# Second-row transposes, low parts and weight splits at the joins of twenty stages placed elsewhere, and the last attention's gate nonlinearity taken out of its copies

### What is the reference?

```python
def swiglu(x, w_gate, w_up, w_down):
    return (jax.nn.silu(x @ w_gate) * (x @ w_up)) @ w_down

# first_block, for each of two layers
f = swiglu(rmsnorm(h, g[0]), ffn_w_gate[i, 0], ffn_w_up[i, 0], ffn_w_down[i, 0])
h = h + 0.5 * rmsnorm(f, g[1])
m = mixer(rmsnorm(h, g[2]))
h = h + rmsnorm(m, g[3])
f = swiglu(rmsnorm(h, g[4]), ffn_w_gate[i, 1], ffn_w_up[i, 1], ffn_w_down[i, 1])
h = h + 0.5 * rmsnorm(f, g[5])
gate = jax.nn.sigmoid(rmsnorm(h, g[6]) @ ple_w_gate[i])
h = h + rmsnorm(gate * (p[i] @ ple_w_proj[i]), g[7])

# second_block: short convolution, then attention with 16 heads of 64 (256 rows are one causal block)
q, k, v, z = jnp.split(rms_norm(h, g) @ w_in, 4, axis=-1)
q = rms_norm(heads(q), q_gain) * (HEAD_DIM ** -0.5)
k = rms_norm(heads(k), k_gain)
p = softmax(q @ k.T - slope * distance)      # causal, per head
y = (p @ v) * jax.nn.silu(z)
h = h + y @ w_out
```

### What was edited?

At the joins of stages TensorE's transposes of second rows come later: the first four after a part of the third slot (after the third slot where the stage before is a gated embedding), and the last four after the third slot (after the fourth there). VectorE makes the second rows' low part of one half right after its product with the gain, and no longer both products first; at the very start it puts the first weight split between products and low parts. ScalarE splits four weight slots and not six ahead of the second rows at the very start; in the embedding's projection two splits stand nearer to the second rows' work. In the last attention the copies of gate columns are plain copies; Silu runs in place over the stored rows of both t, once for each half of the columns; two loads of ScalarE's function table are written out; `mb_turn_y(0, 0)` moves into the last group, and its rounding (`mb_y_hi`) and low part (`mb_y_lo`) to one stage earlier.

```diff
--- before.py
+++ after.py
@@ -289,7 +289,7 @@
         cv = {n: sem("cv_" + n) for n in ("mul", "turned", "flat", "step", "y", "pad")}
         mb = {n: sem("mb_" + n) for n in (
             "sq", "sq_step", "r", "normed", "turned", "flat", "s", "t", "max", "negmax", "exp",
-            "pt", "pt_flat", "o", "recip", "rows", "gated", "y_turned")}
+            "pt", "pt_flat", "o", "recip", "rows", "silu", "gated", "y_turned")}
 
         block = ctx.enter_context(nc.Block())
 
@@ -487,7 +487,7 @@
 
         @block.tensor
         def _(pe):
-            def products(bank, t, n, j, c0, hi, lo, first, last, sign):
+            def products(bank, t, n, j, c0, hi, lo, first, last, sign, between=None):
 
                 pe.wait_ge(lo_made, lin(n + 1, RING, j))
                 rows = slice(t * P, (t + 1) * P)
@@ -497,6 +497,8 @@
                     pe.matmul(bank[:, :], a, wh, start=(first and c == 0), stop=False, skip_group_check=True)
                     pe.matmul(bank[:, :], a, wl, start=False, stop=False, skip_group_check=True)
                     mm = pe.matmul(bank[:, :], b, wh, start=False, stop=(last and c == SC - 1), skip_group_check=True)
+                    if between and c == 0:
+                        between()
                 if sign is not None:
                     mm.then_inc(sign, 1)
 
@@ -520,13 +522,15 @@
                         pe.wait_ge(x_lo_made, 4 * new_x + 2 * t + (2 * s) // per + 1)
                     last = s == per - 1
                     sign = sums_done if last else (slot_used if t == 1 else None)
-                    products(sums[(ph.group0 + m) % BANKS], t, n, j, SC * s, hi, lo, s == 0, last, sign)
+                    products(sums[(ph.group0 + m) % BANKS], t, n, j, SC * s, hi, lo, s == 0, last, sign, hooks.get((s, 0)))
                     if s in hooks:
                         hooks[s]()
 
             def turn_new(b):
 
-                return {1: lambda: turn_h(b, 1, [0]), 2: lambda: turn_h(b, 1, [1])}
+                if boundaries[b].startswith("ple"):
+                    return {2: lambda: turn_h(b, 1, [0]), 3: lambda: turn_h(b, 1, [1])}
+                return {(2, 0): lambda: turn_h(b, 1, [0]), 2: lambda: turn_h(b, 1, [1])}
 
             def turn_h(b, t, parts=range(2)):
 
@@ -899,9 +903,9 @@
 
             yb4 = y_base("moba")
             hooks = {3: lambda: mb_turn(0, 0), 5: lambda: mb_turn(1, 0), 7: lambda: mb_turn(0, 1),
-                     15: lambda: (mb_turn_y(0, 0), mb_stage(7))}
-            hooks.update({8 + k: lambda k=k: mb_stage(k) for k in range(7)})
-            in_proj("moba_in", 9, hooks, {10: {2: lambda: mb_turn(1, 1)}})
+                     }
+            hooks.update({8 + k: lambda k=k: mb_stage(k) for k in range(8)})
+            in_proj("moba_in", 9, hooks, {10: {2: lambda: mb_turn(1, 1)}, 15: {(3, 0): lambda: mb_turn_y(0, 0)}})
             out_proj("moba_out", None, y_hi, y_lo,
                      {0: lambda: pe.wait_ge(y_lo_made, yb4 + 1), 2: lambda: pe.wait_ge(y_lo_made, yb4 + 2),
                       4: lambda: pe.wait_ge(y_lo_made, yb4 + 3), 6: lambda: pe.wait_ge(y_lo_made, yb4 + 4)},
@@ -985,12 +989,14 @@
                     split(split_next[0])
                     split_next[0] += 1
 
-            def x_part(b, t):
+            def x_part(b, t, between=None):
 
                 for q in range(2):
                     act.wait_ge(xg_made, 4 * b + 2 * t + q + 1)
                     act.activation(x_hi[:, 4 * q:4 * q + 4, t * P:(t + 1) * P],
                                    xg[:, q, :].rearrange("p (c t) -> p c t", c=4), ACT.Copy).then_inc(x_hi_made, 1)
+                    if between and q == 0:
+                        between()
 
             def h_squares(b, t):
 
@@ -1037,7 +1043,7 @@
 
             def start(ph, b):
 
-                split_to(ph.slot0 + 6)
+                split_to(ph.slot0 + (6 if b else 4))
                 x_part(b, 1)
                 h_squares(b, 1)
                 split_to(ph.slot0 + 8)
@@ -1148,8 +1154,8 @@
                 split_to(ph.slot0 + 6)
                 for m in range(4):
                     if m == 3:
-
-                        x_part(b, 1)
+                        split_to(ph.slot0 + 7)
+                        x_part(b, 1, lambda: split_to(ph.slot0 + 8))
                         h_squares(b, 1)
 
                     copy_rows(ph, m, work[:, EW_E + (2 * (m % 2) + m // 2) * 512:EW_E + (2 * (m % 2) + m // 2 + 1) * 512],
@@ -1328,6 +1334,10 @@
                     if hd >= 2:
                         act.wait_ge(mb["o"], hd - 1)
                     act.activation(work[:, at + 384:at + 768], mb_p_bank(hd)[:, 0:384], ACT.Copy).then_inc(mb["pt_flat"], 1)
+                if k == 6:
+                    mb_y_hi(0, 0)
+                if k in (0, 5):
+                    act.preload_act_table_set("natural_log_exp_and_others")
                 for hd in range(2 * k, 2 * k + 2) if k < MH // 2 else ():
                     sm = soft[:, 6 * (hd % 8):6 * (hd % 8) + 6]
                     at = MW_HEAD + (hd % 2) * 768
@@ -1338,6 +1348,11 @@
                         cols = slice(at, at + P) if t == 0 else slice(at + P, at + 384)
                         act.activation(work[:, cols], work[:, cols], ACT.Exp, scale=MDH ** -0.5, bias=sm[:, t:t + 1],
                                        accum_out=sm[:, 2 + t:3 + t]).then_inc(mb["exp"], 1)
+
+            def mb_silu(half):
+
+                act.wait_ge(act_read, ph.act0 + 14 + 2 * half)
+                act.activation(work[:, MW_Z:MW_Z + 1024], work[:, MW_Z:MW_Z + 1024], ACT.Silu).then_inc(mb["silu"], 1)
 
             def mb_y_hi(half, i):
                 act.wait_ge(mb["y_turned"], 2 * half + i + 1)
@@ -1356,9 +1371,9 @@
                     if half:
                         act.wait_ge(mb["gated"], t + 1)
                     dst = work[:, MW_Z + t * 512:MW_Z + (t + 1) * 512]
-                if m == 15:
-                    mb_y_hi(0, 0)
-                copy_rows(ph, m, dst, ACT.Silu if i == 3 else ACT.Copy)
+                copy_rows(ph, m, dst)
+                if m == 13:
+                    mb_silu(0)
                 if m in (1, 3, 5):
                     split_to(ph.slot0 + 2 * m + 10)
                 if m in (3, 5, 7):
@@ -1372,6 +1387,7 @@
                     if m == 9:
                         mb_flat(1, 1)
                     split_to(min(ph.slot0 + 24 + 2 * (m - 8), SLOTS - 4))
+            mb_silu(1)
             mb_y_hi(0, 1)
             mb_stage(8)
             split_to(SLOTS - 2)
@@ -1398,19 +1414,36 @@
                     split(split_next[0])
                     split_next[0] += 1
 
-            def x_part(b, t):
+            def x_part(b, t, between=None):
 
                 gain = pre_gain[boundaries[b]]
-                for q in range(2):
+
+                def scaled(q):
                     dve.wait_ge(h_turned, 4 * b + 2 * t + q + 1)
                     dve.tensor_tensor(xg[:, q, :].rearrange("p (c t) -> p c t", c=4),
                                       turn[2 * t + q][:, :].rearrange("p (c t) -> p c t", c=4),
                                       gain[:, 4 * q:4 * q + 4].unsqueeze(2).to_broadcast([P, 4, P]), ALU.mult).then_inc(xg_made, 1)
-                for q in range(2):
+
+                def low(q):
                     dve.wait_ge(x_hi_made, 4 * b + 2 * t + q + 1)
                     dve.tensor_tensor(x_lo[:, 4 * q:4 * q + 4, t * P:(t + 1) * P],
                                       xg[:, q, :].rearrange("p (c t) -> p c t", c=4),
                                       x_hi[:, 4 * q:4 * q + 4, t * P:(t + 1) * P].bitcast(F32), ALU.subtract).then_inc(x_lo_made, 1)
+
+                if t == 0:
+                    scaled(0)
+                    scaled(1)
+                    if between:
+                        between()
+                    low(0)
+                    low(1)
+                else:
+                    scaled(0)
+                    low(0)
+                    if between:
+                        between()
+                    scaled(1)
+                    low(1)
 
             def gain_rows(name, t):
 
@@ -1541,7 +1574,7 @@
             dve.wait_ge(gains_turned, 1)
             dve.tensor_copy(gains_a[:, :], turn[2][:, 0:P]).then_inc(gains_made, 1)
             dve.wait_ge(gains_made, 1)
-            x_part(0, 0)
+            x_part(0, 0, lambda: split_to(1))
             split_to(4)
             ffn(0, 0)
 
@@ -1640,7 +1673,7 @@
                 ph = PHASES[f"ple_proj{layer}"]
                 name = f"ple_gate{layer}"
                 split_to(ph.slot0 + 6)
-                x_part(b, 1)
+                x_part(b, 1, lambda: split_to(ph.slot0 + 7))
                 split_to(ph.slot0 + 8)
 
                 def first(t):
@@ -1812,7 +1845,7 @@
                 dve.wait_ge(mb["rows"], 16 * half + 16)
                 for t in range(NT):
                     y = work[:, (MW_Q, MW_K)[half] + t * 512:(MW_Q, MW_K)[half] + (t + 1) * 512]
```

(6 more changed lines are left out.)

### Where does the old version spend its time?

The page is one execution under the profiler, slowest core; times in us unless marked ns, Lnnn a source line. Parts: engine busy times, 40 slices in busy tenths (PEclk is TensorE's granted clock), DMA queues, the critical chain, the costliest instruction groups (busy, mean ns, idle before and its releaser), DMA issues. The chain is left out here.

```text
span 1410.7 us, 19001 instructions
## 1 busy us (share of the span) xinstructions
PE 1389.1 (98%) x6458; PEld 1143.5 (81%) x6458; DVE 845.5 (60%) x1066; ACT 728.6 (52%) x1026; POOL 66.3 (5%) x117
## 2 busy tenths in 40 slices
PE   8999999999999999999999999999999999999998
PEld 6888888888888888878888888878888878888776
DVE  6555766666665555575555554575555675577665
ACT  5444454444454445474444455664444565555683
POOL 1000010000010000010000000010000110002000
PEclk9999999999999999999999999999999999999998
DMA  7656545555645666446567554455666455545431
GB/s 241 190 185 207 183 158 190 180 190 192 201 139 188 194 207 219 153 148 212 178 197 236 164 179 135 135 164 178 188 214 231 143 180 193 182 152 174 147 120 61
DMA packets 186525, 251.41 MB, mean 178 GB/s; under 512 B 15540, under 2 KB 115420, under 8 KB 186460
## 3 DMA queue, kind: packets, MB, share of 16 engines
q1 hardware_dynamic: 186172, 250.43, 55.0%
q10 hardware_dynamic: 288, 0.13, 0.0%
HBM read 249.45 MB, written 1.05 MB: 178 GB/s over the span
## 5 line engine op out<-in xcount | busy, mean ns | idle before, releaser
L1392 DVE TENSOR_TENSOR w_lo<-raw,w_hi 128x1024 fp32r<-128x1024 f32 x460 | 539.6, 1220 | 181.8 <-ACT w_hi L980 180.7
L980 ACT ACTIVATE w_hi<-raw 128x1024 fp32r<-128x1024 f32 x460 | 460.6, 1051 | 135.4 <-PE sums L499 66.9
L497 PE MATMUL sums<-w_hi,x_hi 128*128 128x512 f32 x1312 | 522.4, 398 | 4.8 <-DVE x_lo L1411 3.7
L499 PE MATMUL sums<-w_hi,x_lo 128*128 128x512 f32 x1312 | 512.4, 391 | 0.0
L498 PE MATMUL sums<-w_lo,x_hi 128*128 128x512 f32 x1312 | 511.5, 390 | 0.0
L497 PEld LDWEIGHTS sums<-w_hi,x_hi 128*128 128x128 f32 x1312 | 246.9, 188 | 58.3 <-issue 9.9
L499 PEld LDWEIGHTS sums<-w_hi,x_lo 128*128 128x128 f32 x1312 | 246.5, 188 | 52.1
L498 PEld LDWEIGHTS sums<-w_lo,x_hi 128*128 128x128 f32 x1312 | 247.2, 188 | 49.2 <-issue 1.0
L497 PE MATMUL sums<-w_hi,y_hi 128*128 128x512 f32 x512 | 202.0, 395 | 0.0
L498 PE MATMUL sums<-w_lo,y_hi 128*128 128x512 f32 x512 | 200.0, 391 | 0.0
L499 PE MATMUL sums<-w_hi,y_lo 128*128 128x512 f32 x512 | 200.0, 391 | 0.0
(11 more groups left out here) (171 smaller groups left out, 780.9 us busy)
## 6 DMA issues: line engine op xcount, KB each, us to landing
raw<-in_ffn_w_gate_dram SPq DMA_DIRECT2D x176, 256.0 KB, 3.9
raw<-in_ffn_w_up_dram SPq DMA_DIRECT2D x176, 256.0 KB, 4.8
raw<-in_ffn_w_down_dram SPq DMA_DIRECT2D x176, 256.0 KB, 3.9
raw<-in_ret_w_in_dram SPq DMA_DIRECT2D x96, 256.0 KB, 4.0
raw<-in_conv_w_in_dram SPq DMA_DIRECT2D x64, 256.0 KB, 4.0
raw<-in_attn_w_in_dram SPq DMA_DIRECT2D x64, 256.0 KB, 3.9
raw<-in_sb_w_in_dram SPq DMA_DIRECT2D x48, 256.0 KB, 3.6
raw<-in_ret_w_out_dram SPq DMA_DIRECT2D x32, 256.0 KB, 4.5
```

Source lines behind the costliest of these rows:

```text
L497: pe.matmul(bank[:, :], a, wh, start=(first and c == 0), stop=False, skip_group_check=True)
L499: mm = pe.matmul(bank[:, :], b, wh, start=False, stop=(last and c == SC - 1), skip_group_check=True)
L980: act.activation(w_hi[:, n % RING].rearrange("p c n -> p (c n)"), raw[:, n % RAW].rearrange("p c n -> p (c n)"), ACT.Copy).then_inc(hi_mad ...
L1392: dve.tensor_tensor(w_lo[:, n % RING].rearrange("p c n -> p (c n)"), raw[:, n % RAW].rearrange("p c n -> p (c n)"), w_hi[:, n % RING].rear ...
```

### How long did it take before?

| | us |
|---|---|
| time, median of 3 runs (lowest to highest) | 1412.06 (1410.77 to 1412.9) |
| the profiled execution's own time | 1412.48 |
| its span in the trace | 1410.7 |
| TensorE busy (PE) | 1389.1, 98% |
| VectorE busy (DVE) | 845.5, 60% |
| ScalarE busy (ACT) | 728.6, 52% |
| TensorE clock granted, mean of the span | 0.996 of full speed |

### Did it help?

Change in run time: -0.35%.

The changed kernel took 1406.59 us (median of 9 runs, 1406.07 to 1407.5) against 1412.06 us for the kernel before (9 runs beside it, 1410.2 to 1412.9). The ratio is 0.9965 with a 95% interval of 0.9954 to 0.9975: faster by 5.5 us, half of the 11 us that were forecast. The profiled execution's span fell from 1410.7 to 1404.8 us.

A forecast was written before the change was run, and what follows sets the result against it. TensorE, busy 98% of the span, was taken as the bound, with only its waits to win. Start 3.5, joins 2 + 2 and last attention 3.7 summed to 11 us, giving 1401 us, range 1397 to 1407.

The forecast's parts named there:

- The bound: Whole kernel: TensorE sets the time, busy 98% of the span, and only its waits can be won.
- Start: At the kernel's start, late low parts and slow matmuls go: 4 us, less 0.5 for later splits.
- 2.3 us stall: At the start, the second rows' low part comes 2.3 us late behind two splits waiting for weights; four splits ahead remove this.
- Joins: At joins of stages, earlier low parts save 2 us and later transposes behind the embeddings another 2 us.
- the small stalls: At five plain joins and two behind embeddings, low part before second product removes 0.2 us lateness and 0.15 refilling each: 2 us.
- the two waits for h: Behind the embeddings, transposes one slot later cut 1.7 us waits to 0.3, low part then 0.4 late: 2 us together.
- Last attention: In the last attention, removed waits and slow matmuls, less 3 us given back, save about 3.7 us net.
- the removed waits: In the last attention, 1.1 us for first exponentials, 3.9 for y's first low part and 1.7 of slow matmuls go.
- the forecast's slower case: Second Silu pass with table load (2.4 us) and later transposes lengthen TensorE's waits, slow clock behind: 1415 us; slower 0.03.

### Why half of the forecast gain came

The forecast was 11 us: 7.5 from the start and the joins of stages, 3.7 from the last attention. The measured gain was 5.5 us, ratio 0.9965 (0.9954 to 0.9975). With the start and the joins alone it was 5.0 us, ratio 0.9964 (0.995 to 0.9977); with the last attention's part alone there was none. The main cause is the order in which the change put ScalarE's work in the last attention: it held back two things that TensorE waits for. With both orders undone the kernel took 1400.6 us against 1411.74, 11.1 us less.

**The bound was right.** TensorE was busy 98% of the span before. From trace to trace the span fell by 5.9 us: TensorE's idle time by 3.7 us, and its busy time by 2.2 us (1389.1 to 1386.9) for the same matmuls.

**Start: right.** 3.5 us were forecast, from four weight splits instead of six ahead of the second rows and from the first weight's low part made earlier. The trace is 4.4 us ahead at the first join, of which some 0.6 us is not the change's: with the old start code and only the last attention changed, the first product began at 10.88 us, where the trace of the kernel before has 11.49, and its first weight was split at 6.70 and not at 7.31. The 2.3 us stall there had a half-clock stretch behind it (granted clock 0.76 of full between 17 and 24 us before, 1.00 after), and it went as well.

**Joins: near in the traces, with one step missed.** Forecast were 2 us for the small stalls (seven of 0.2 us with 0.15 of refilling each, which make 2.45) and 2 us for the two waits for h. Four plain joins gave 0.64 to 0.72 us each, twice what the shown stall of 0.19 us and the refilling had been put at, and the fifth, into the last attention, 0.3. The joins behind an embedding gave 1.0 and 1.2 us, where the forecast's terms make 1.35 each. Missed was the price in the embeddings' projections: VectorE now makes one half's low part before the second product, and ScalarE's rounding of the second half, the row squares and the weight splits behind them come later, so that TensorE waits 0.6 us for a weight and loses 0.8 us in each of two. Putting only the moved splits back made this wait 0.9 us and the kernel no faster (1407.12 us), so the splits are not the cause; the transposes of the second rows did not move there. The order of low part and product as the cause is read from the traces and was not run alone. With the joins alone the trace is 7.7 us ahead at the last attention's first matmul, against 7.5 forecast, but 6.9 us at the end, since 0.8 us is spent on waits in the last attention. And by medians this kernel gained 5.0 us, as the kernel before took 1410.63 us beside it and 1412.48 us in the traced execution. So up to 2.5 us of the 7.5 did not reach the measured time. Why executions of the kernel before spread from 1409.8 to 1414.6 us stays open; those with only the last attention changed spread likewise (1410.4 to 1413.6).

**Last attention: the step that failed.** The forecast said that the removed waits (3.9 us for y, 1.1 for exponentials, 1.7 of slow clock) would be given back only to 3 us, since ScalarE and VectorE would be 2 to 2.5 us earlier. The attention part alone, with the old joins, measured 1.0004 (0.9995 to 1.0012) of the kernel before: the term of 3.7 us measured nothing, and the whole 6.7 us of the three came back. The joins alone had within the noise the ratio of the whole change, 0.9964 against 0.9965. Nor was it mainly the exponentials, the probabilities' copies and the second gate that held TensorE, as the forecast had it, but VectorE's scores of the last heads (2.2 us) and the low part of y's second quarter (3.7 us). The table loads went as counted, from nine to four of 1.28 us, but time saved on ScalarE counts only where the instruction that TensorE waits for gets earlier, and two things in ScalarE's in-order list kept it late. Both were undone, alone and together:

- The rounding of y's first quarter was put ahead of the exponentials of heads 12 and 13, before its source existed. ScalarE sat idle 4.41 us for TensorE's transposes, the exponentials started 2.5 us later than their maxima allowed, the splits and VectorE's scores of the last head came 1.9 us later, and TensorE waited 2.2 us for those scores. With the rounding back in its old place the kernel took 1403.4 us, and the median span fell by 3.2 us. The forecast's sum had no term for this idle time.
- The second Silu pass, with its table load 2.3 us, was put ahead of the rounding of y's second quarter. Its result is wanted by the second gate only, 8 us after it ends; the rounding is what head 15's transposes wait for. TensorE waited 3.7 us, at nearly the same length as the wait that was to go. With the pass two splits later the wait was gone, the kernel took 1404.08 us, and the median span fell by 2.5 us. The forecast named this pass, but saw the probabilities' copies behind it and not this rounding.

With both undone the kernel took 1400.6 us, ratio 0.9919 (0.9907 to 0.9932), and its median span was 6.0 us shorter, about the sum of the two. In the traces a half-clock stretch (matmuls of 0.63 instead of 0.39 us) remained with either alone undone and was gone with both. That is the main cause of the missing half: the order of ScalarE's list around two roundings of y. That this kernel's gain of 11.1 us is the forecast's 11 does not bear out its sum: the joins alone gave 5.0 us and not 7.5, so that about 6 us came from the last attention, and not 3.7.

**What the forecast's slower case named** was the Silu pass and the later transposes. The first did cost time. The second shows no longer wait in the trace: the transposes' waits for h fell from 3.3 to 0.5 us. The kernel was not slower.

The Trainium skill, page "ScalarE: Activation LUTs", section "What ACT_TABLE_LOAD costs", gives about 1.28 us for a load and about 1.38 us more for draining the engine. The traces agree with the first, at 1.28 us for every load. They do not show the second: in the changed kernel the load of 1373.53 follows the last read of an exponential's sum, which ends at 1373.51, and the Silu starts 0.01 us after the load.

### What carries over to other kernels?

When a wait of the engine that sets the time is to go, follow the next few waits for the same resource as well: here head 13's wait for y went, and head 15's for the same kind of value took its place. Before an instruction is moved earlier in an in-order list, compare the time at which its source exists with the time of the new place, since the engine's idle time between them delays everything behind it (4.41 us here). And look at what stands behind a pass that saves table loads: here its own reader came 8 us later, and two splits' delay of the pass was worth about 2.5 us.

### What did the runs show of the hardware?

A wait of 2.2 us was enough for a half-clock stretch in one kernel and not in another: with the Silu pass later the pairs of 64-column matmuls right behind it took 0.64 us, while in the changed kernel a wait of the same length was followed by pairs of 0.39 us, and the slow ones came behind the next wait, of 3.7 us. With the last attention's part alone they took 0.64 us behind it too. So the price of a wait can't be read from its length alone; what decides was not shown. Slow matmuls of 512 columns started 0.43 us apart, full-speed ones 0.23 us. The Trainium skill, page "TensorE: Matmul & The Clock Gate", section "Wait — 56ns, not 53.3ns?", puts back-to-back starts at 512 columns at 0.427 us at 1.2 GHz and 0.216 us at 2.4 GHz; the slow distance agrees, the fast one here is 0.227 us.
